# Seven more chunks of a SwiGLU FFN by Strassen's form: two of three column pieces inside one half, and a norm spread over three chunks

## The chip, the cores and the metric

The kernel runs as one program on the 8 cores of one Trainium2 chip. Each core works on its own tokens and reads the same weights; no core waits for another. The time is device microseconds of the slowest core.

## The reference

A two-layer trunk. Layer 0 is FFN, S5 mixer (a diagonal state space model with a GLU), FFN; layer 1 is FFN, gated convolution, FFN; every block is residual and stands behind an RMSNorm, and a last RMSNorm ends the trunk. There are four FFNs (f = 0 to 3), each with D = 1024 and a hidden width of 4096:

```python
for i in range(DEPTH):                                        # DEPTH = 2
    x = x + 0.5 * _ffn_half(x, norm_g[i, 0], ffn_w_gate_up[i, 0], ffn_w_down[i, 0])
    h = _rmsnorm(x, norm_g[i, 1])
    ...                                                       # m: S5 mixer (i = 0), gated conv (i = 1)
    x = x + m.astype(x.dtype)
    x = x + 0.5 * _ffn_half(x, norm_g[i, 2], ffn_w_gate_up[i, 1], ffn_w_down[i, 1])
y = _rmsnorm(x, final_norm_g)
```

`_ffn_half` is RMSNorm, gate and up projections, silu(gate) * up, and the down projection.

## The kernel before, in words

Channels lie on the 128 partitions and tokens on the columns. A core has 2176 token columns in two halves h = 0, 1 of 1088 each; x stays on chip in float32 (`x[:, h, ct, :]`, eight channel tiles ct). A half is worked on in three column pieces, `PC`: 408, 408 and 272. A chunk (f, c, h) is one eighth of an FFN's hidden width for one half: four hidden blocks j of 128, for each of which, and for each column piece n, `pe_acc` makes a gate group (8 matmuls, K = 1024) and an up group (8); then 24 down groups (`DOWN`: 8 output tiles m by 3 pieces, 4 matmuls each) are added to x. That is 192 + 96 matmuls in a chunk. f = 1 is layer 0's last FFN; its half 1 is the chunks (1, 0, 1) to (1, 7, 1), one after another, after (1, 7, 0).

Every engine runs its own instruction list, written out by hand in one order for all; semaphores tie the lists together. TensorE (PE) runs the groups. ScalarE (ACT) takes silu of each gate group into one of four `tmp` buffers (`act_silu`, L1455). VectorE (DVE) multiplies it with the up group (`dve_hid`, L1711) and adds each down group to x (`dve_add`, L1721). GpSimd (POOL) issues the DMA of each weight piece (`pool`, L826; 512 KB in HBM, cast to 16 bits on the way) into one of `NWBF` = 5 buffers, as soon as PE has ended the piece five earlier; four gate/up pieces and two down pieces make a chunk. PSUM has eight banks: six (`MAINB`) go round in `_number`, each group waiting for what last read its bank; two are for side work.

Between the groups there are slots, `slot_of(f, c, h, u)`, u = 0 to 11 in a chunk, where side work goes. The norm of the next layer for a half is one: ACT squares x tile by tile as the last chunk's additions end (`act_square`, L1358), POOL adds the squares up (`pool_add`, L863), PE sums over the partitions with a matrix of ones (`pe_norm`, L954, slots 3 and 5), ACT takes Ln and Exp (`act_norm`, L1429 and L1433, slot 4), DVE multiplies x by the weight and the factor in 24 operations (`dve_norm`, L1683). For norm (3, 0) they stand in chunks (1, 0, 1) and (1, 1, 1), kind "slow"; for norm (3, 1) in chunk (2, 0, 0). The end state of the S5 scan is made in slots of (1, 3, 1) (`dve_states`).

f = 2 and 3 have a joint pass (`pe_series`, JC) that treats the two halves of tokens as the two columns of a 2x2 block product and K as the two rows: Strassen's form with seven products of K = 512 for eight. `pe_unit` runs the products P1 to P7 over pieces of 364 or 360 columns; P1 and P2 share a bank (A), P6, P7 and P4 another (B), P5 and P3 a third (C), and the partial results are made between them: T1 (ACT copies P1, L1369), U2 (L1763), U3 (L1767), C22 (L1770), C21 (L1784), H1 (L1787), C12 (L1790), H2 (L1799) on DVE, two Silu on ACT (L1373, L1383). POOL makes four sums of weight blocks per piece (`pool_sums`, L849 to L854), and DVE eight differences of inputs (`dve_tsum`, L1738) into `sb_T`. A piece serves three units there.

Of the kernel before, what the change touches and what calls it, by code (L numbers as in the profile page):

```python
# [62 lines left out]
class Kernel:  # L63


    def __init__(self):
        nc = bass.Bass("TRN2", target_bir_lowering=False, dynamic_dma_scratch_size=4096)
        self.nc = nc
        self._dram()
        self._sbuf()  # L70
        self._sems()
        self._number()
# [43 lines left out]
    def _sbuf(self):  # L116
# [116 lines left out]
    def _sems(self):  # L233
# [70 lines left out]
    def _number(self):  # L304
        self.gneed = []
        self.gbank = []
        self.bank_last = {}
        self.nbank = 0
        self.xc = {}
        self.xlast = {}  # L310
# [132 lines left out]
        def ffn_last(base):
# [28 lines left out]
        def conv(h):  # L472
# [149 lines left out]
    def slot_of(f, c, h, u):  # L622
# [216 lines left out]
    def pool_sums(self, i):  # L839
# [130 lines left out]
    def pe_slot(self, kind, arg, s):  # L970
# [373 lines left out]
    def act_square(self, k, h, m):  # L1344
# [113 lines left out]
    def act_ffn(self, f, c, h):  # L1458
        if (f, c, h) == LAST:
            return self.act_ffn_last()  # L1460
        A = self.nc.scalar
        for j in range(4):
            for n in range(3):
# [222 lines left out]
    def dve_slot(self, kind, arg, s):  # L1686
# [37 lines left out]
    def dve_tsum(self, f, q):  # L1724
# [632 lines left out]
```

## Time and profile before

| | us |
|---|---|
| median of 3 runs | 3373.93 |
| lowest and highest of them | 3221.63, 3774.78 |
| profiled execution, slowest core | 3220.15 |
| its span, first to last instruction | 3219.1 |
| spans of the eight cores | 3216.6 to 3219.1 |
| granted clock of TensorE, all cores | 0.999 |
| PE, DVE, ACT, POOL busy | 99%, 69%, 24%, 19% |

The profile is one execution, read on its slowest core. "Busy" of an engine is the time in which at least one of its instructions ran. The chain of waits goes back from the last instruction, at each step to what released it. Times in the trace are us from the span's start. Matmuls overlap in the array, so one that starts every 0.15 us is shown with a duration of 0.32; what counts is the distance of the starts.

### The profile page before, as it was taken

To read this page: it belongs to the slowest core of one execution; us is meant where nothing else is said; L and a number is where in the kernel's file an instruction comes from. 1 tells how busy PE (TensorE), PEld (TensorE's weight loads), DVE (VectorE), ACT (ScalarE), POOL (GpSimd) and SP (SyncE) were. 2 spreads that over 40 slices of the span, in tenths; PEclk is the share of its full clock that TensorE was granted. 3 is DMA by queue.
4 is the path that set the end of the run, shared out by engine and by line. 5 is a ranking of instruction groups with operands and counts; after the bars stand their busy time and mean duration, and the time that the engine had idled before them with its cause. 6 is when DMAs were issued, how large, how long until landed. Compare 5 with 4: busy or idle time off the path is not lost.

```text
span 3219.1 us, 64306 instructions; the slowest of 8 cores (3216.6 to 3219.1 us)
## 1 busy us (share of the span) xinstructions
PE 3187.2 (99%) x21116; PEld 2026.1 (63%) x21116; DVE 2227.3 (69%) x4759; ACT 785.7 (24%) x1488; POOL 615.1 (19%) x633
## 2 busy tenths in 40 slices
PE   8999999999999999999999999999999999999998
PEld 6666666666666666666666666666666666666665
DVE  7777677765677755544368888885767578888646
ACT  4222322223222224111122222221311222222123
POOL 0001300002200013000024222212221232222020
PEclk9999999999999999999999999999999999999999
DMA  8755677664577643444443222222443432222245
GB/s 181 159 100 92 116 153 135 118 113 87 100 140 133 109 82 62 79 74 74 78 68 53 40 40 39 39 40 44 75 81 64 73 67 40 40 41 40 47 68 148
DMA packets 187535, 268.39 MB, mean 83 GB/s; under 512 B 96464, under 2 KB 132944, under 8 KB 187216
## 3 DMA queue, kind: packets, MB, share of 16 engines
q0 software_dynamic: 53136, 192.47, 36.2%
q1 hardware_dynamic: 132448, 69.58, 8.6%
q8 instruction: 183, 3.00, 0.4%
q10 hardware_dynamic: 1632, 2.23, 0.3%
q14 instruction: 136, 1.11, 0.1%
HBM read 428.71 MB, written 30.06 MB: 143 GB/s over the span
## 4 chain that ended last, share of the span: by engine, by line
PE 93%; POOL 3%; DVE 2%; issue 1%; DMA 1%; ACT 1%; SPq 0%; DVEq 0%; ACTq 0%; POOLq 0%
PE ps L966 45%; PE ps L1025 18%; PE ps L1127 17%; PE ps L1044 10%; POOL sb_rstd L863 2%; PE ps L1272 2%; DVE sb_xnh L1683 1%; DMA sb_x<-xT 1%; PE ps L1092 0%; PE ps L1216 0%; PE ps L1229 0%; PE ps L1193 0%; POOL sb_ssum L863 0%; DVE sb_x L1721 0%; PE ps L954 0%
## 5 line engine op out<-in xcount | busy, mean ns | idle before, releaser
L966 PE MATMUL ps<-sb_xnh,sb_wh 128*128 128x408 f16 (+1 forms) x8064 | 1262.6, 317 | 0.6 <-ACT sb_tmp L1455 0.6
L966 PEld LDWEIGHTS ps<-sb_xnh,sb_wh 128*128 128x128 f16 x8064 | 782.7, 98 | 448.0 <-issue 3.3
L1711 DVE TENSOR_TENSOR sb_hid<-ps,sb_tmp 128x408 bf16<-128x408 f32 (+1 forms) x504 | 267.6, 534 | 616.6 <-PE ps L966 483.7
L1127 PE MATMUL ps<-sb_hid,sb_wbf 128*128 128x408 bf16 (+1 forms) x3936 | 613.0, 317 | 6.6 <-DVE sb_x L1721 6.5
L1455 ACT ACTIVATE sb_tmp<-ps 128x408 f32<-128x408 f32 (+1 forms) x504 | 234.6, 472 | 1293.3 <-PE ps L966 1283.9
L1721 DVE SCALAR_TENSOR_TENSOR sb_x<-ps,sb_x 128x408 f32<-128x408 f32 (+1 forms) x1008 | 495.3, 530 | 74.8 <-PE ps L1127 43.2
L1127 PEld LDWEIGHTS ps<-sb_hid,sb_wbf 128*128 128x128 bf16 x3936 | 383.9, 98 | 228.9 <-issue 11.3
L826 POOL DMA_DIRECT2D sb_wh<-wpc x212 | 115.4, 545 | 1876.2 <-PE ps L966 843.5
L1044 PE MATMUL ps<-sb_hidj,sb_wbf 128*128 128x364 bf16 (+1 forms) x2112 | 326.5, 317 | 1.1 <-DVE sb_x L1809 1.1
L1809 DVE SCALAR_TENSOR_TENSOR sb_x<-ps,sb_x 128x364 f32<-128x364 f32 (+1 forms) x528 | 278.7, 534 | 40.6 <-DVE sb_x L1809 4.3
L966 PE MATMUL ps<-sb_xn,sb_wbf 128*128 128x408 bf16 (+1 forms) x1920 | 296.7, 317 | 1.5 <-DVE sb_ze L2049 1.5
L1025 PE MATMUL ps<-sb_T,sb_sum 128*128 128x364 f16 (+1 forms) x1584 | 286.5, 317 | 0.0
L1044 PEld LDWEIGHTS ps<-sb_hidj,sb_wbf 128*128 128x128 bf16 x2112 | 205.9, 98 | 120.0 <-issue 1.8
L966 PEld LDWEIGHTS ps<-sb_xn,sb_wbf 128*128 128x128 bf16 x1920 | 187.3, 98 | 109.3 <-issue 2.5
L1025 PEld LDWEIGHTS ps<-sb_T,sb_sum 128*128 128x128 f16 x1584 | 154.5, 98 | 89.1 <-issue 0.9
L1025 PE MATMUL ps<-sb_xnh,sb_wh 128*128 128x364 f16 (+1 forms) x1056 | 205.4, 317 | 0.3 <-ACT sb_t L1369 0.2
L826 POOL DMA_DIRECT2D sb_wbf<-wpc x152 | 83.5, 551 | 605.5 <-PE ps L966 431.7
L863 POOL TENSOR_TENSOR sb_rstd<-sb_rstd,sb_sq 128x1088 f32<-128x1088 f32 x72 | 179.9, 2499 | 54.0 <-ACT sb_sq L1358 47.5
L1369 ACT ACTIVATE sb_t<-ps 128x364 f32<-128x364 f32 x132 | 62.5, 473 | 391.5 <-PE ps L1025 308.0
L1025 PEld LDWEIGHTS ps<-sb_xnh,sb_wh 128*128 128x128 f16 x1056 | 102.8, 98 | 59.8 <-issue 0.9
L1358 ACT ACTIVATE sb_sq<-sb_x 128x1088 f32<-128x1088 f32 x84 | 92.3, 1107 | 98.0 <-POOL sb_rstd L863 55.3
L1373 ACT ACTIVATE sb_sg<-ps 128x364 f32<-128x364 f32 x132 | 62.5, 473 | 181.0 <-DVE ps L1784 173.8
(210 smaller groups left out, 2497.0 us busy)
## 6 DMA issues: line engine op xcount, KB each, us to landing
sb_wh<-wpc POOLq DMA_DIRECT2D x212, 512.0 KB, 6.2
sb_wbf<-wpc POOLq DMA_DIRECT2D x152, 512.0 KB, 7.6
sb_cs<-w_cs SPq DMA_DIRECT2D x20, 408.0 KB, 6.8
sb_x<-xT SPq DMA_DIRECT2D x8, 544.0 KB, 15.2
w_xs<-sb_xn SPq DMA_DIRECT2D x16, 272.0 KB, 6.9
sb_U<-w_xs SPq DMA_DIRECT2D x128, 34.0 KB, 3.9
sb_xn<-w_ys SPq DMA_DIRECT2D x128, 34.0 KB, 5.6
yT<-sb_x SPq DMA_DIRECT2D x8, 544.0 KB, 10.4
```

The lines of the kernel that those rows point to most:

```text
L826: G.dma_start(out=dst[p % NWBF][:, :], in_=self.d_wpc[self.piece_src[p]]).then_inc(self.ld_w[p % NWBF], 16)
L863: G.tensor_tensor(out[:, :], self.rstd[:, :], self.sq[m % 2][:, :], ALU.add).then_inc(self.p_acc, 1)
L966: mm = T.matmul(self.bank(g)[:, 0:nsz], w[:, k, :], xn[:, h, k, n0:n0 + nsz], start=(k == 0), stop=(k == KT - 1))
L1025: mm = T.matmul(self.bank(g)[:, 0:psz], lhs[:, k, :], rhs[:, k, p0:p0 + psz], start=(nm in ("P1", "P6", "P5") and k == 0), stop=(k == 3), ...
L1044: mm = T.matmul(self.bank(g)[:, 0:psz], wv[kk // 2][:, kk % 2, m * 128:(m + 1) * 128], self.hidj[:, kk, p, h, 0:psz], start=(kk == 0), sto ...
L1127: mm = T.matmul(self.bank(g)[:, 0:nsz], wv[kk // 2][:, kk % 2, m * 128:(m + 1) * 128], self.hid[:, kk, n0:n0 + nsz], start=(kk == 0), stop ...
L1272: mm = T.matmul(self.bank(g)[:, 0:nsz], wv[:, k, m % 2 * 128:m % 2 * 128 + 128], self.zg[:, k, n0:n0 + nsz], start=(k == 0), stop=(k == KT ...
L1358: A.activation(dst[:, :], self.x[:, h, m, :], AF.Square).then_inc(self.a_sq, 1)
L1455: A.activation(self.tmp[u % 4][:, 0:nsz], self.bank(self.g[("gate", f, c, h, j, n)])[:, 0:nsz], AF.Silu).then_inc(self.a_t, 1)
L1711: V.tensor_tensor(self.hid[:, j, n0:n0 + nsz], self.bank(self.g[("up", f, c, h, j, n)])[:, 0:nsz], self.tmp[u % 4][:, 0:nsz], ALU.mult).th ...
L1721: V.scalar_tensor_tensor(self.x[:, h, m, n0:n0 + nsz], self.bank(self.g[("down", f, c, h, m, n)])[:, 0:nsz], 0.5, self.x[:, h, m, n0:n0 + ...
L1809: V.scalar_tensor_tensor(self.x[:, h, m, p0:p0 + psz], self.bank(self.g[("down", f, c, h, m, p)])[:, 0:psz], 0.5, self.x[:, h, m, p0:p0 + ...
```

## The change

The chunks (1, 1, 1) to (1, 7, 1) (`HALF`) make gate and up of column pieces 0 and 1 by Strassen's form, with the two pieces (408 columns each) as the two columns of the block product: seven products of four matmuls each in place of 32 matmuls. Column piece 2 (272) stays as it was. One unit is one hidden block j, 28 units in all, and each takes its own weight piece. The unit's order on PE is P1, P6, gate of piece 2, P2, P7, P5, up of piece 2, P4, P3; a unit takes five banks. POOL makes the four weight sums for each unit. The eight input differences (`sb_hT`) are made by DVE in chunk (1, 0, 1). The down groups of these chunks go in the order `HDOWN`, with piece 2 of four output tiles first.

Norm (3, 0) is moved by one chunk: its PE and ACT parts from slots 3 to 5 of (1, 0, 1) to those of (1, 1, 1), its 24 DVE operations one to a slot from slot 6 of (1, 1, 1) to slot 5 of (1, 3, 1). The five parts of `dve_states` go into the down phases of (1, 2, 1) to (1, 6, 1). The DMA scratch is doubled, and the ring of banks starts anew after a joint pass.

```diff
+HALF = [(1, c, 1) for c in range(1, 8)]
+HUNITS = [(f, c, h, j) for f, c, h in HALF for j in range(4)]
+HP = 408
+HDOWN = ([(0, 2), (1, 2), (2, 2), (3, 2), (0, 0), (1, 0), (0, 1), (1, 1), (2, 0), (2, 1), (3, 0), (3, 1)]
+         + [(m, n) for m in range(4, KT) for n in range(3)])
-        nc = bass.Bass("TRN2", target_bir_lowering=False, dynamic_dma_scratch_size=4096)
+        nc = bass.Bass("TRN2", target_bir_lowering=False, dynamic_dma_scratch_size=8192)
...
+        def ffn_half(f, c, h, base):
+            for j in range(4):
+                w = HUNITS.index((f, c, h, j))
+                piece(("gu", f, c, h, j), base + j)
+                u = self.tu[("hid", f, c, h, j, 2)] = len(self.tu)
+                A, need = hopen()
+                hproduct(w, "P1", need, A)
+                B, need = hopen()
+                hproduct(w, "P6", need, B)
+                group(("gate", f, c, h, j, 2), self.a_t, u + 1)
+                hproduct(w, "P2", (self.a_hw, self.haw[(w, "T1")]), A)
+                hproduct(w, "P7", (self.d_hw, self.hdw[(w, "U2")]), B)
+                C, need = hopen()
+                hproduct(w, "P5", need, C)
+                group(("up", f, c, h, j, 2), self.d_t, u + 1)
+                hproduct(w, "P4", (self.d_hw, self.hdw[(w, "U3")]), B)
+                hproduct(w, "P3", (self.d_hw, self.hdw[(w, "C22")]), C)
+                self.bank_last[A] = (self.a_hw, self.haw[(w, "C11")])
+                self.bank_last[B] = (self.d_hw, self.hdw[(w, "H1")])
+                self.bank_last[C] = (self.d_hw, self.hdw[(w, "H2")])
...
+            ring = [self.ring[(self.nbank + i) % MAINB] for i in range(MAINB)]
+            early = [b for b in ring if b not in (B, C)] + [B]
+            self.ring = [C] + early[3:] + early[:3]
+            self.nbank = 0
+            for i, (m, n) in enumerate(HDOWN):
+                group(("down", f, c, h, m, n), self.d_x, add(f, c, h, m, n), early[i % 5] if i < 8 else None)
...
+        for w, (f, c, h, j) in enumerate(HUNITS):
+            p = self.piece[("gu", f, c, h, j)] + 1
+            if w >= NSUM:
+                p = max(p, self.piece[("gu", *HUNITS[w - NSUM])] + NWBF)
+            self.at_piece.setdefault(p, []).append(("half", w))
...
-        if (f, c, h) == (1, 3, 1):
-            return ("states", None, u)
-        if (f, h) == (1, 1) and c < 2:
-            return ("slow", (3, 0), c * 12 + u)
+        if (f, c, h) == (1, 0, 1):
+            return ("hts", None, u)
+        if (f, h) == (1, 1) and c in (1, 2, 3):
+            return ("slow", (3, 0), (c - 1) * 12 + u)
...
+    def pool_hsums(self, w):
+        G = self.nc.gpsimd
+        P = self.piece[("gu", *HUNITS[w])]
+        if w == 0:
+            G.wait_ge(self.d_hT, 8)
+        if w >= NSUM:
+            G.wait_ge(self.pe_grp, self.done("hP3", w - NSUM))
+        G.wait_ge(self.ld_w[P % NWBF], 16 * (P // NWBF + 1))
...
+        G.tensor_tensor(s[:, 0], a[:, 2], a[:, 3], ALU.add).then_inc(self.p_hs, 1)
+        G.tensor_tensor(s[:, 2], a[:, 0], a[:, 2], ALU.subtract).then_inc(self.p_hs, 1)
+        G.wait_ge(self.p_hs, 4 * w + 1)
+        G.tensor_tensor(s[:, 1], s[:, 0], a[:, 0], ALU.subtract).then_inc(self.p_hs, 1)
+        G.wait_ge(self.p_hs, 4 * w + 3)
+        G.tensor_tensor(s[:, 3], a[:, 1], s[:, 1], ALU.subtract).then_inc(self.p_hs, 1)
...
+    def pe_ffn_half(self, f, c, h):
...
+            self.pe_hproduct(w, "P1")
+            T.wait_ge(self.p_hs, 4 * w + 4)
+            if w == 0:
+                T.wait_ge(self.d_hT, 8)
+            self.pe_hproduct(w, "P6")
+            self.pe_acc(self.g[("gate", f, c, h, j, 2)], wv[:, 0], h, 2, half=True)
+            self.pe_hproduct(w, "P2")
+            self.pe_hproduct(w, "P7")
+            self.pe_hproduct(w, "P5")
+            self.pe_acc(self.g[("up", f, c, h, j, 2)], wv[:, 1], h, 2, half=True)
+            self.pe_hproduct(w, "P4")
+            self.pe_hproduct(w, "P3")
+            for n in range(3):
+                self.pe_slot(*self.slot_of(f, c, h, j * 3 + n))
...
+    def act_half(self, w):
+        A = self.nc.scalar
+        i = w % 2
+        A.wait_ge(self.pe_grp, self.done("hP1", w))
+        if w >= 2:
+            A.wait_ge(self.d_hw, self.hdw[(w - 2, "C21")])
+        else:
+            A.wait_ge(self.d_hT, 8)
+        A.activation(self.ht1[i][:], self.bank(self.g[("hP1", w)])[:, 0:HP], AF.Copy).then_inc(self.a_hw, 1)
+        if HUNITS[w][3] > 0:
+            self.act_half2(w - 1)
+        self.act_silu(*HUNITS[w], 2)
+        A.wait_ge(self.pe_grp, self.done("hP2", w))
+        if w >= 2:
+            A.wait_ge(self.d_hw, self.hdw[(w - 2, "H1")])
+        A.activation(self.hsg[i][:], self.bank(self.g[("hP2", w)])[:, 0:HP], AF.Silu).then_inc(self.a_hw, 1)
+        if HUNITS[w][3] == 3:
+            self.act_half2(w)
...
+                A.wait_ge(self.d_x, self.xv(f, c, h, m, 1 if (f, c, h) in HALF and m < 4 else 2))
...
-            if 6 <= s < 12:
-                self.dve_norm(arg[0], arg[1], range(2 * (s - 6), 2 * (s - 5)))
-            elif s >= 12:
-                self.dve_norm(arg[0], arg[1], range(s, s + 1))
+            if 6 <= s < 30:
+                self.dve_norm(arg[0], arg[1], range(s - 6, s - 5))
...
+    def dve_ffn_half(self, f, c, h):
...
+            V.wait_ge(self.pe_grp, self.done("hP6", w))
+            V.wait_ge(self.a_hw, self.haw[(w, "T1")])
+            V.tensor_tensor(u2, b6, t1, ALU.add).then_inc(self.d_hw, 1)
+            if j > 0:
+                self.dve_half2(w - 1)
+            self.dve_slot(*self.slot_of(f, c, h, j * 3))
+            V.wait_ge(self.pe_grp, self.done("hP7", w))
+            V.tensor_tensor(u3, b6, t1, ALU.add).then_inc(self.d_hw, 1)
+            V.wait_ge(self.pe_grp, self.done("hP5", w))
+            V.wait_ge(self.d_hw, self.hdw[(w, "U3")])
+            V.tensor_tensor(u3, b5, u3, ALU.add).then_inc(self.d_hw, 1)
+            self.dve_hid(f, c, h, j, 2)
+            self.dve_slot(*self.slot_of(f, c, h, j * 3 + 1))
+            V.wait_ge(self.pe_grp, self.done("hP4", w))
+            V.tensor_tensor(b6, b6, t1, ALU.add).then_inc(self.d_hw, 1)
+            V.wait_ge(self.d_hw, self.hdw[(w, "C21")])
+            V.wait_ge(self.a_hw, self.haw[(w, "C11")])
+            V.tensor_tensor(self.hid[:, j, 0:HP], b6, sg, ALU.mult).then_inc(self.d_hw, 1)
+            V.wait_ge(self.pe_grp, self.done("hP3", w))
+            V.wait_ge(self.d_hw, self.hdw[(w, "U2")])
+            V.tensor_tensor(b5, b5, u2, ALU.add).then_inc(self.d_hw, 1)
+            self.dve_slot(*self.slot_of(f, c, h, j * 3 + 2))
+        for i, (m, n) in enumerate(HDOWN):
+            if i == 2:
+                self.dve_half2(w)
+            if i == 14 and 2 <= c < 7:
+                self.dve_states(c - 2)
+            self.dve_add(f, c, h, m, n)
```

The results of a unit in order: T1 and S2 (`act_half2`) on ACT; U2, H2 of the unit before (`dve_half2`), U3, C22, the product of piece 2, C21, H1 and C12 on DVE.

## Rows read from the trace of the kernel before

**Rows 1.** The page: span, first line of part 1, and the chain's shares by engine.

```profile
span 3219.1 us, 64306 instructions; the slowest of 8 cores (3216.6 to 3219.1 us)
...
PE 3187.2 (99%) x21116; PEld 2026.1 (63%) x21116; DVE 2227.3 (69%) x4759; ACT 785.7 (24%) x1488; POOL 615.1 (19%) x633
...
PE 93%; POOL 3%; DVE 2%; issue 1%; DMA 1%; ACT 1%; SPq 0%; DVEq 0%; ACTq 0%; POOLq 0%
```

**Rows 2.** The chain of waits in order of time: start us, length us, what.

```profile
257.25 2.76 PE ps L966 x16
...
1310.13 29.49 PE ps L966 x192
1339.63 14.75 PE ps L1127 x96
...
1605.07 14.75 PE ps L1127 x96
1619.81 10.13 PE ps L966 x64
...
1876.03 51.61 PE ps L1025 x336
```

**Rows 3.** Table by stretch: stretch, length, engines' busy us (instructions), PEclk, DMA share, GB/s.

```profile
1310.00:1620.00 310.00, 310.00 (x2021) 197.44 (x2019) 141.29 (x277) 45.96 (x90) 30.48 (x46) 1.00 0.43 74
1795.00:1846.00 51.00, 51.00 (x334) 32.44 (x333) 42.98 (x83) 16.39 (x35) 16.49 (x18) 1.00 0.30 53
```

**Rows 4.** Timeline, a unit of the joint pass: start, length, instruction, idle before.

```profile
1876.80 0.47 ACT L1369 ACTIVATE sb_t<-ps 128x364 f32<-128x364 f32 x1 [30.23 <-PE ps L1025]
...
1877.44 0.54 DVE L1763 TENSOR_TENSOR sb_u<-ps,sb_t 128x364 f32<-128x364 f32 x1 [0.70 <-ACT sb_t L1369]
...
1878.70 0.54 DVE L1787 TENSOR_TENSOR sb_hidj<-ps,sb_sg 128x364 bf16<-128x364 f32 x1 [0.17 <-DVE ps L1784]
```

**Rows 5.** Groups by line and shape, VectorE: busy us, mean ns, idle before.

```profile
L1721 DVE SCALAR_TENSOR_TENSOR sb_x<-ps,sb_x 128x408 f32<-128x408 f32 x672 | 380.3, 580 | 73.6 <-PE ps L1127 42.9 <-DVE sb_x L1721 0.9 <-DVE sb_ms_re L2199 0.2
...
L1711 DVE TENSOR_TENSOR sb_hid<-ps,sb_tmp 128x408 bf16<-128x408 f32 x336 | 194.8, 582 | 477.5 <-PE ps L966 419.2 <-ACT sb_tmp L1455 58.2
...
L1721 DVE SCALAR_TENSOR_TENSOR sb_x<-ps,sb_x 128x272 f32<-128x272 f32 x336 | 142.6, 431 | 1.3 <-DVE sb_x L1721 0.9 <-PE ps L1127 0.2
...
L1683 DVE SCALAR_TENSOR_TENSOR sb_xnh<-sb_x,sb_small,sb_rstd 128x408 f16<-128x408 f32 x112 | 68.2, 635 | 0.0
```

**Rows 6.** Timeline, GpSimd in the joint pass: a DMA issue and the last sum.

```profile
1820.04 0.53 POOL L826 DMA_DIRECT2D sb_wbf<-wpc  x1 [6.57 <-PE ps L1025]
...
1824.10 1.16 POOL L854 TENSOR_TENSOR sb_sum<-sb_wh,sb_sum 128x512 f16<-128x512 f16 x1
```

**Rows 7.** Timeline of chunk (1, 0, 1): norm matmuls of (3, 0) and ScalarE.

```profile
1275.22 0.65 PE L954 MATMUL ps<-sb_ssum,sb_onesr 128*128 128x408 f32 x2 [0.86 <-POOL sb_ssum L863]
...
1277.95 1.28 ACT L1429 ACT_TABLE_LOAD   x1
...
1279.24 0.91 ACT L1429 ACTIVATE sb_rstd<-ps 128x408 f32<-128x408 f32 x2
...
1281.02 1.28 ACT L1433 ACTIVATE sb_rstd<-sb_rstd 128x408 f32<-128x408 f32 x3
```

**Rows 8.** Timelines of VectorE and GpSimd at 1691 and at 746 us.

```profile
1691.58 1.65 DVE L1738 TENSOR_TENSOR sb_T<-sb_xnh,sb_T 128x2176 f16<-128x2176 f16 x1
...
1692.05 2.20 POOL L852 TENSOR_TENSOR sb_sum<-sb_sum,sb_wh 128x512 f16<-128x512 f16 x1
...
746.21 2.50 POOL L863 TENSOR_TENSOR sb_rstd<-sb_rstd,sb_sq 128x1088 f32<-128x1088 f32 x1
...
746.32 2.70 DVE L2024 SCALAR_TENSOR_TENSOR sb_x<-sb_tmp,sb_x 128x272 f32<-128x272 f32 x1
```

**Rows 9.** Timeline at the end of chunk (1, 7, 1): first square, last addition on GpSimd.

```profile
1609.08 1.11 ACT L1358 ACTIVATE sb_rstd<-sb_x 128x1088 f32<-128x1088 f32 x1 [4.39 <-DVE sb_x L1721]
...
1627.21 2.49 POOL L863 TENSOR_TENSOR sb_ssum<-sb_rstd,sb_sq 128x1088 fp32r<-128x1088 f32 x1
```

More of the change, by code:

```diff
@@ L225, in _sbuf @@
         o[0] = off
+        self.hT = place("sb_hT", [128, 4, 4, HP], F16)
+        self.hsums, self.ht1, self.hu2, self.hu3, self.hsg = [], [], [], [], []
+        for i in range(NSUM):
+            self.hsums.append(place("sb_hsum%d" % i, [128, 4, 4, 128], F16))
+        for i in range(2):
+            self.ht1.append(place("sb_ht1_%d" % i, [128, HP], F32))
+            self.hu2.append(place("sb_hu2_%d" % i, [128, HP], F32))
+            self.hu3.append(place("sb_hu3_%d" % i, [128, HP], F32))
+            self.hsg.append(place("sb_hsg_%d" % i, [128, HP], F32))
+        assert o[0] <= end, (o, end)
+        o[0] = off
         self.lastsq = place("sb_lastsq", [128, 2, KT, 408], F32R)
@@ L308, in _number @@
         self.nbank = 0
+        self.ring = list(range(MAINB))
         self.xc = {}
@@ L326, in group @@
             if b is None:
-                b = self.nbank % MAINB
+                b = self.ring[self.nbank % MAINB]
                 self.nbank += 1
@@ L441, in series @@
                         w += 1
+            self.ring = [(self.banks(w)[0] + i) % MAINB for i in range(MAINB)]
+            self.nbank = 0
         def ffn_last(base):
@@ L976, in pe_slot @@
             self.pe_s5(arg, s)
+    def pe_ffn_half(self, f, c, h):
+        T = self.nc.tensor
+        for j in range(4):
+            w = HUNITS.index((f, c, h, j))
+            P = self.piece[("gu", f, c, h, j)]
+            self.wait_piece(P)
+            wv = self.wh[P % NWBF][:, :].rearrange("p (h k c) -> p h k c", h=2, k=KT)
+            self.pe_hproduct(w, "P1")
[12 more added lines that the diff above has]
+                self.pe_slot(*self.slot_of(f, c, h, j * 3 + n))
+        P = self.piece[("dn", f, c, h, 0)]
+        self.wait_piece(P)
+        self.wait_piece(P + 1)
+        wv = [self.wbf[(P + i) % NWBF][:, :].rearrange("p (k c) -> p k c", k=2) for i in range(2)]
+        for m, n in HDOWN:
+            n0, nsz = PC[n]
+            if (m, n) == (0, 2):
+                T.wait_ge(self.d_t, self.tu[("hid", f, c, h, 3, 2)] + 1)
+            elif m == 0:
+                T.wait_ge(self.d_hw, self.hdw[(w, ("H1", "H2")[n])])
+            g = self.g[("down", f, c, h, m, n)]
+            self.open(g)
+            for kk in range(4):
+                mm = T.matmul(self.bank(g)[:, 0:nsz], wv[kk // 2][:, kk % 2, m * 128:(m + 1) * 128],
+                              self.hid[:, kk, n0:n0 + nsz], start=(kk == 0), stop=(kk == 3))
+            mm.then_inc(self.pe_grp, 1)
@@ new lines, in pe_hproduct @@
+    def pe_hproduct(self, w, nm):
+        T = self.nc.tensor
+        f, c, h, j = HUNITS[w]
+        P = self.piece[("gu", f, c, h, j)]
+        a = self.wh[P % NWBF][:, :].rearrange("p (b k c) -> p b k c", b=4, k=4)
+        s = self.hsums[w % NSUM]
+        x, t = self.xnh[:, h], self.hT
+        lhs, rhs = {"P1": (a[:, 0], x[:, 0:4, 0:HP]), "P2": (a[:, 1], x[:, 4:8, 0:HP]),
+                    "P3": (s[:, 3], x[:, 4:8, HP:2 * HP]), "P4": (a[:, 3], t[:, 3]), "P5": (s[:, 0], t[:, 0]),
+                    "P6": (s[:, 1], t[:, 1]), "P7": (s[:, 2], t[:, 2])}[nm]
+        g = self.g[("h" + nm, w)]
+        self.open(g)
+        for k in range(4):
+            mm = T.matmul(self.bank(g)[:, 0:HP], lhs[:, k, :], rhs[:, k, :],
+                          start=(nm in ("P1", "P6", "P5") and k == 0), stop=(k == 3), skip_group_check=True)
+        mm.then_inc(self.pe_grp, 1)
@@ L1358, in act_square, with act_half2 @@
         A.activation(dst[:, :], self.x[:, h, m, :], AF.Square).then_inc(self.a_sq, 1)
+    def act_half(self, w):
[4 more added lines that the diff above has]
+            A.wait_ge(self.d_hw, self.hdw[(w - 2, "C21")])
+        else:
+            A.wait_ge(self.d_hT, 8)
[9 more added lines that the diff above has]
+            self.act_half2(w)
+    def act_half2(self, w):
+        A = self.nc.scalar
+        v = self.bank(self.g[("hP3", w)])[:, 0:HP]
+        A.wait_ge(self.d_hw, self.hdw[(w, "C12")])
+        A.activation(v, v, AF.Silu).then_inc(self.a_hw, 1)
     def act_series(self, f):
@@ L1698, in dve_slot @@
             self.dve_s5(arg, s)
-        elif kind == "states":
-            self.dve_states(s)
+        elif kind == "hts" and 3 <= s < 11:
+            self.dve_htsum(s - 3)
         elif kind == "tsum" and 3 <= s < 11:
@@ L1740, in dve_series, with dve_half2 @@
+    def dve_half2(self, w):
+        V = self.nc.vector
+        j = HUNITS[w][3]
+        V.wait_ge(self.a_hw, self.haw[(w, "S2")])
+        V.wait_ge(self.d_hw, self.hdw[(w, "C22")])
+        V.tensor_tensor(self.hid[:, j, HP:2 * HP], self.bank(self.g[("hP5", w)])[:, 0:HP], self.hu3[w % 2][:],
+                        ALU.mult).then_inc(self.d_hw, 1)
     def dve_series(self, f):
```

80 lines of the change are left out of this document (75 added, 5 removed).

## The prediction, made before the kernel ran

> **What bounds the kernel now.** I read the page's span, busy shares and chain first: TensorE (PE) is busy 99% of 3219.1 us and carries 93% of the chain that ended last [rows 1]. So the question is what happens to the stretch that is edited. In the chain of waits each of its seven chunks is one unbroken 29.49 us piece of gate and up (192 matmuls) and one of 14.75 us (96 down matmuls), from 1310.13 to 1619.81 us: 309.7 us, 44.24 a chunk, with no wait in it [rows 2]. The table by stretch says the same: PE busy all 310 us at granted clock 1.00, the upper of the two levels (2.4 GHz); VectorE (DVE) 141, ScalarE (ACT) 46, GpSimd (POOL) 30 [rows 3]. Matmul columns set the time here, and DVE has room, if not everywhere.
>
> A matmul of 408 columns costs 2.76/16 = 0.173 us, and since 192 in the mix 408, 408, 272 take 29.49 us, one of 272 costs 0.115. Does a Strassen product cost more per matmul? The joint pass has them: 336 in 51.61 us, 0.1536 each at a mean of 362.7 columns, just as in 29.49/192 [rows 2]. No extra price.
>
> **Saved.** Per hidden block (a "unit") two column pieces cost 32 matmuls of 408 columns; seven products of four cost 28. Four saved x 28 units x 0.1725 = **19.3 us**. A unit is now 28 x 0.1725 + 16 x 0.115 = 6.68 us of PE.
>
> **The round trips inside a unit** (times from the start of P1, PE unstalled): P1 ends 0.69, P6 1.38, gate piece 2.30, P2 2.99, P7 3.69, P5 4.38, up piece 5.30, P4 5.99, P3 6.68. P2 waits for T1, P7 for U2, P4 for U3, P3 for C22. In the joint pass ACT starts 0.15 us after a product's slot is over (P1 there 1876.03 to 1876.65 [rows 2], T1 1876.80), DVE 0.17 after ACT, a dependent DVE pair has a 0.17 gap, one ACT pass is 0.47 at 364 columns [rows 4]; I take 0.5 at 408, and 0.15 from DVE back to PE. DVE costs 0.58 per PSUM operation of 408 columns, an addition 0.57 (408) and 0.42 (272), a norm operation 0.61 [rows 5]. T1 is ready at 1.4 and needed at 2.30; U2 at 2.3 for 2.99; U3 at 4.6 for 5.30; C22 at 5.3 for 5.99. Each has over 0.6 us. Without a slot's work DVE does 7 x 0.58 + 0.43 = 4.5 us in 6.68. I price these waits at 0; if the cover fails it is 28 times whatever is missing (a rival).
>
> **Down.** HDOWN starts with the four 272-column groups, 1.8 us, hiding the last H1 and H2: after C12 at 1.4 us past the last P3, two additions and H2 end at about 2.8, needed at 3.2. Banks come round in order. 24 additions are 16 x 0.57 + 8 x 0.42 = 12.5 of 14.75 us, so the state step moved there (two operations of 512 columns, about 0.8 each by the norm row) fits at 0; what comes late is an addition, with five other banks free. SP's stores of the states wait for it three and a half chunks longer; nobody waits for these stores before the conv layer.
>
> **POOL.** One sum set in the joint pass takes from its DMA issue at 1820.04 to 1825.26: 5.2 us [rows 6]. Units 2 and 3 of a chunk have theirs released at the end of the unit before last, so 6.68 + 0.69 = 7.4 us: 2.1 spare, cost 0. Those of units 0 and 1 run a down phase ahead. The DMA issues behind a set move by up to 5 us; a piece is asked for at least three units (20 us) before use, so 0. The first set waits for the eight new difference operations (two of 408 columns each, both inputs in SBUF) near the end of chunk 0, 15 us before its use: 0. The doubled DMA scratch and the reset of the bank ring at a series' end: 0; I see no wait there that they would add or take.
>
> **Norm of the next layer, three parts.**
> (a) It leaves chunk 0. There PE stood 0.86 us before the norm matmuls until POOL's last addition ended [rows 7], and a matmul's shown end lies behind its slot, so **1.0 us gained**; its matmuls (0.6) only move. The earlier hold by ACT's squares stays.
> (b) In chunk 1 ACT's part comes after unit 1: table load 1.28, three Ln (two are 0.91) 1.3, three Exp 1.28 [rows 7], all ahead of the next T1. In chunk 0 six banks and four buffers covered that; now P2 waits for T1. From P1's start T1 ends near 4.1, P2 starts at 4.25 in place of 2.30: 1.95. Then the reload for Silu (1.28) makes S2 and so H2 late: 0.37 before the up piece, 0.19 at P4, 0.3 in the next unit. **2.9 us lost**. The low end is 2.0 (P2 alone); the high end 4.2, if the Copy of T1 wanted a table too. On a table switch the rows show 1.28 us and the next activation 0.01 later (1277.95, 1279.24 [rows 7]). The Trainium skill (ScalarE: Activation LUTs, "What ACT_TABLE_LOAD costs") puts a drain of about 1.38 us on top, 2.66 for a switch; by it the two switches would lose some 2.8 more, the total being near 3213. The row decides.
> (c) The 24 norm operations go one to a slot over eight units (units 2 and 3 of chunk 1, all of chunk 2, units 0 and 1 of chunk 3). DVE then does 4.5 + 1.7 plus gaps of 0.3, 6.5 of 6.68 us: 0.2 spare. And POOL now works beside it. The trace shows what that does when both read two SBUF operands: beside DVE differences a POOL sum took 2.20 us for 1.16 [rows 6, 8]; a 272-column DVE operation took 2.70, where an addition of that size takes 0.43, beside a POOL addition of 2.50 [rows 5, 8]. Norm operations have two SBUF inputs; in the joint pass nothing like them ran beside sums. POOL sums run in units 1, 2 and 3 from 0.7 to 5.4 us and at the start of down; the first slot (about 3.3) and the last of the unit before (about 1.6) fall in it, the middle one (5.9) behind. So two norm operations per unit each wait 0 to 1.15, 0.57 in the mean: 1.15, less the 0.2 spare, and less a part that falls into waits: I take 0.8 for each of the six contended units, 4.8, and 0.5 at each of two starts of down where DVE is late with the first additions: **5.8 us lost**. Ends: 0.5 (nothing meets), and 6 x 2.3 + 2.3 = 16 (each waits a whole sum). This is the Trainium skill's rule (SBUF — State Buffer, "Who interferes with whom") that a DVE instruction with two SBUF inputs and a GpSimd instruction that reads SBUF shut each other out for a whole instruction. By that rule the middle of these ends holds, by the plain durations the low one.
>
> **End of chunk 7.** ACT's squares follow the additions, POOL's seven additions follow the squares and end at 1629.70; PE reaches the norm matmuls at 1629.94 [rows 2, 9], so the slack is nil. HDOWN finishes m = 0 in its seventh group (from the fifth), with H2 in front. From the start of down: C12 1.4, then (0,2), (1,2), H2, (2,2), (3,2), (0,0), (1,0), (0,1) end at about 5.15; squares 5.3 and 6.4, POOL from 7.6. Now the first square is at 4.0 [rows 9] and POOL starts at 6.3. **1.35 us lost** (ends 0.5 and 2).
>
> **Sum.** 19.3 + 1.0 - 2.9 - 5.8 - 1.35 = 10.3 us. The profiled execution took 3220.15 us (span 3219.1): **3210 us**, 0.3% less. Of the three runs shown the lowest, 3221.63, agrees with it; the median, 3373.93, lies 154 higher, and my figure stands at the level of the profiled execution. Low end of all terms: 20.3 - 2.0 - 0.5 - 0.5 = 17.3, 3203. High end: 20.3 - 4.2 - 16 - 2 = -1.9, 3222.
>
> **Rivals.**
> *A, nothing meets.* Norm operations and sums miss each other, or fp32 ones don't block: 3204. For it: the norm operations of 408 columns average 0.635 us now [rows 5], unstretched; against it: in that pass POOL computed nothing beside them, and the 2.70 us case is fp32. 10%.
> *B, the sums come late.* If in the contended units each sum takes the 2.2 us of rows 8, a set is 4 x 2.2 + 0.6 = 9.4 against 7.4: PE waits 2.0 before P6 in six units, 12 in place of 4.8: 3217. This is the same rule of the skill with POOL as the one shut out; it needs a norm operation per sum, and there are two for four. 12%.
> *C, DVE's answers set the pace in all 28 units* (slower than before). PE would wait at P7 or P4 each time because T1, U2, H2, U3 stand in one line over two in-order queues. With 0.8 us per unit: 3210 + 22 = 3232. It eats the gain from 0.37 us per unit. For it: both queues are in order, and behind each waiting instruction stand three others; against: the joint pass, fuller on DVE (43 of 51 us [rows 3]), doesn't stall, and here each trip has 0.6 us or more. 8%.
> *D, the change does not do what it says*, for instance waits in chunks 4 to 7 that I don't see, or the reordered ring costing at each down: about 3220 give or take 5. 8%.
> My own case has 62%.
>
> **Range.** 3200 to 3226: A, B, D and the bounds are in it, most of C is out. A measurement of this kernel tells about 2% (64 us) from no change; no case here reaches it. Faster by over 2%: 0.02; within 2%: 0.95; slower by over 2%: 0.03.
>
> **What the profile after would show.** In chunks 4 to 7, 41.5 us per chunk, with PE unbroken. In chunk 1 one wait of about 2 us of PE for ACT's T1 and small ones after. In chunks 1 to 3 norm operations and sums longer than 0.61 and 1.15, and PE waiting for DVE, near 1 us per unit; chunk 2 about 45 us. At the end of chunk 7 PE waiting about 1.3 us for POOL. Chunk 0 shorter by 1. I am wrong if chunks 4 to 7 hold waits (C, D), if norm operations stay at 0.6 (A), or if PE waits for POOL's sums (B).

## The result and the profile after

The changed kernel took 3236.35 us, the median of 20 runs (lowest 3232.89), the kernel before 3220.65 beside it; the ratio is 1.0045, 95% interval 1.0029 to 1.0061. I had forecast 3210 and a range of 3200 to 3226: it went the other way. In some executions, of the experiments too, some cores had a lower granted clock than the others, so where an interval is wide I also name the times of those in which no core had one. The columns of the views are those explained above; line numbers are the new kernel's (L1145 a product of the new form, L1080 its plain groups, L1127 its down groups, L1887 the norm operations, L963 to L968 POOL's sums, L1969 U2).

The page after, against [rows 1], has 112 matmuls fewer and a longer span:

```profile
span 3232.1 us, 64849 instructions; the slowest of 8 cores (3228.5 to 3232.1 us)
...
PE 3179.5 (98%) x21004; PEld 2018.0 (62%) x21004; DVE 2329.3 (72%) x4907; ACT 799.7 (25%) x1516; POOL 742.1 (23%) x745
```

The chain of waits gives the chunks, against [rows 2] (a down phase or a first product marks each):

```profile
1308.23 1.38 PE ps L1145 x8
...
1362.58 1.38 PE ps L1145 x8
...
1419.84 1.38 PE ps L1145 x8
...
1451.75 14.75 PE ps L1127 x96
1466.50 1.38 PE ps L1145 x8
...
1493.23 14.75 PE ps L1127 x96
...
1617.81 0.48 PE ps L1127 x4
...
1643.53 0.65 PE ps L1068 x2
```

and the table by stretch, chunks 1, 2, 3 and then 4 to 7:

```profile
1308.20:1362.60 54.40, 47.33 (x278) 28.47 (x276) 38.08 (x63) 12.61 (x24) 21.49 (x22) 0.91 0.35 59
1362.60:1419.80 57.20, 47.11 (x273) 27.96 (x272) 46.92 (x71) 7.66 (x16) 21.54 (x22) 0.91 0.32 56
1419.80:1466.50 46.70, 41.84 (x274) 26.47 (x272) 38.65 (x66) 7.66 (x16) 21.51 (x22) 1.00 0.39 68
1466.50:1632.60 166.10, 166.10 (x1090) 106.42 (x1089) 118.71 (x233) 36.02 (x69) 84.13 (x83) 1.00 0.46 81
```

Chunks 4 to 7 are what the sum of matmuls says: 41.5 us each (from down phase to down phase 1451.75 to 1493.23, 41.48), TensorE (PE) unbroken. Chunks 1, 2 and 3 take 54.35, 57.26 and 46.66: 12.9, 15.8 and 5.2 too many. The account against the kernel before: 19.3 saved, 1.8 saved in chunk 0 (44.66 for 46.5), 33.8 lost in chunks 1 to 3, 0.8 lost behind chunk 7 (the norm matmuls at 1643.53 stand 25.7 us after the start of that down phase, 24.9 before): +13.5 us, and the spans differ by 13.0.

Where it goes shows in the timelines of chunk 3, one for each engine (VectorE, GpSimd, TensorE):

```profile
1427.41 0.58 DVE L1987 TENSOR_TENSOR ps<-ps,sb_hu 128x408 f32<-128x408 f32 x1
1427.90 3.38 DVE L1887 SCALAR_TENSOR_TENSOR sb_xnh<-sb_x,sb_small,sb_rstd 128x272 f16<-128x272 f32 x1
1431.20 0.57 DVE L1969 TENSOR_TENSOR sb_hu<-ps,sb_ht 128x408 f32<-128x408 f32 x1
```

```profile
1427.61 1.16 POOL L963 TENSOR_TENSOR sb_hsum<-sb_wh 128x512 f16<-128x512 f16 x1
1428.73 1.15 POOL L964 TENSOR_TENSOR sb_hsum<-sb_wh 128x512 f16<-128x512 f16 x1
1429.84 1.14 POOL L966 TENSOR_TENSOR sb_hsum<-sb_hsum,sb_wh 128x512 f16<-128x512 f16 x1
1431.12 1.18 POOL L968 TENSOR_TENSOR sb_hsum<-sb_wh,sb_hsum 128x512 f16<-128x512 f16 x1
```

```profile
1431.92 1.54 PE L1145 MATMUL ps<-sb_hT,sb_hsum 128*128 128x408 f16 x8 [2.40 <-DVE sb_hu L1969]
```

A norm operation of half a microsecond starts 0.3 us into POOL's first sum and ends 0.3 us after the third, at the one place where POOL stands still, 0.14 us between L966 and L968. (The code has a semaphore wait between L964 and L966 too, but it is met by then and makes no gap.) U2 stands behind the norm operation in DVE's queue, and P7 waits 2.40 us for U2. PE's waits over the three chunks:

```profile
PE ps L1145 <- DVE sb_hu L1969: 14.6, 6, 2.5
...
PE ps L1127 <- DVE sb_x L1923: 5.5, 2, 2.8
```

(us in total, times, longest.) Six norm operations make P7 wait for U2. Two stand in the last unit of a chunk, where the first additions of the down phase are behind them. It is not all norm operations; the groups by shape over the three chunks say which:

```profile
L1887 DVE SCALAR_TENSOR_TENSOR sb_xnh<-sb_x,sb_small,sb_rstd 128x272 f16<-128x272 f32 x8 | 27.2, 3396 | 0.0
...
L1887 DVE SCALAR_TENSOR_TENSOR sb_xnh<-sb_x,sb_small,sb_rstd 128x408 f16<-128x408 f32 x16 | 10.1, 631 | 0.0
```

The eight of 272 columns are just those in the third slot of a unit, after C12, when POOL's next set has been let go; the other sixteen, of 408 columns, are as in [rows 5]. Shape and place are one here, so the runs had to part them.

### The profile page after: what moved, and what is told of

It is laid out like the page before. It is cut to its first block, busy times and chain, and to the rows that moved or that the text cites. A ratio compares the mean times of both kernels' runs of the same rounds, so it can differ in the third digit from the quotient of the medians.

```text
span 3232.1 us, 64849 instructions; the slowest of 8 cores (3228.5 to 3232.1 us)
## 1 busy us (share of the span) xinstructions
PE 3179.5 (98%) x21004; PEld 2018.0 (62%) x21004; DVE 2329.3 (72%) x4907; ACT 799.7 (25%) x1516; POOL 742.1 (23%) x745
## 3 DMA queue, kind: packets, MB, share of 16 engines
q14 instruction: 141, 1.16, 0.1%
## 4 chain that ended last, share of the span: by engine, by line
PE 93%; DVE 2%; issue 2%; POOL 1%; ACT 1%; DMA 1%; SPq 0%; DVEq 0%; ACTq 0%; POOLq 0%
PE ps L1080 41%; PE ps L1196 18%; PE ps L1300 14%; PE ps L1215 10%; PE ps L1145 4%; PE ps L1127 3%; PE ps L1445 2%; POOL sb_rstd L977 1%; DVE sb_xnh L1887 1%; DMA sb_x<-xT 1%; PE ps L1389 0%; PE ps L1263 0%; DVE sb_hid L1913 0%; PE ps L1402 0%; PE ps L1366 0%
## 5 line engine op out<-in xcount | busy, mean ns | idle before, releaser
L1080 PE MATMUL ps<-sb_xnh,sb_wh 128*128 128x408 f16 (+1 forms) x7168 | 1118.6, 315 | 0.6 <-ACT sb_tmp L1655 0.6
L1080 PEld LDWEIGHTS ps<-sb_xnh,sb_wh 128*128 128x128 f16 x7168 | 696.5, 98 | 389.9 <-issue 5.5
L1913 DVE TENSOR_TENSOR sb_hid<-ps,sb_tmp 128x408 bf16<-128x408 f32 (+1 forms) x448 | 235.1, 528 | 476.5 <-PE ps L1080 347.7
L1300 PE MATMUL ps<-sb_hid,sb_wbf 128*128 128x408 bf16 (+1 forms) x3264 | 508.5, 317 | 6.7 <-DVE sb_x L1923 6.5
L1655 ACT ACTIVATE sb_tmp<-ps 128x408 f32<-128x408 f32 (+1 forms) x448 | 206.1, 467 | 1046.2 <-PE ps L1080 1033.9
L1300 PEld LDWEIGHTS ps<-sb_hid,sb_wbf 128*128 128x128 bf16 x3264 | 318.1, 98 | 191.4 <-issue 11.3
L1080 PE MATMUL ps<-sb_xn,sb_wbf 128*128 128x408 bf16 (+1 forms) x1920 | 296.7, 317 | 1.4 <-DVE sb_ze L2316 1.3
L1080 PEld LDWEIGHTS ps<-sb_xn,sb_wbf 128*128 128x128 bf16 x1920 | 187.3, 98 | 109.3 <-issue 2.4
L1196 PEld LDWEIGHTS ps<-sb_xnh,sb_wh 128*128 128x128 f16 x1056 | 102.9, 98 | 59.7 <-issue 0.9
L1887 DVE SCALAR_TENSOR_TENSOR sb_xnh<-sb_x,sb_small,sb_rstd 128x408 f16<-128x408 f32 x168 | 113.6, 726 | 0.0
```

What stands on the lines that cost most here:

```text
L1080: mm = T.matmul(self.bank(g)[:, 0:nsz], w[:, k, :], xn[:, h, k, n0:n0 + nsz], start=(k == 0), stop=(k == KT - 1))
L1196: mm = T.matmul(self.bank(g)[:, 0:psz], lhs[:, k, :], rhs[:, k, p0:p0 + psz], start=(nm in ("P1", "P6", "P5") and k == 0), stop=(k == 3), ...
L1300: mm = T.matmul(self.bank(g)[:, 0:nsz], wv[kk // 2][:, kk % 2, m * 128:(m + 1) * 128], self.hid[:, kk, n0:n0 + nsz], start=(kk == 0), stop ...
L1655: A.activation(self.tmp[u % 4][:, 0:nsz], self.bank(self.g[("gate", f, c, h, j, n)])[:, 0:nsz], AF.Silu).then_inc(self.a_t, 1)
L1887: V.scalar_tensor_tensor(dst[:, h, ct, n0:n0 + nsz], self.x[:, h, ct, n0:n0 + nsz], self.gvec[:, k, ct:ct + 1], self.rstd[:, n0:n0 + nsz], ...
L1913: V.tensor_tensor(self.hid[:, j, n0:n0 + nsz], self.bank(self.g[("up", f, c, h, j, n)])[:, 0:nsz], self.tmp[u % 4][:, 0:nsz], ALU.mult).th ...
```

## The experiments

Theory 1: POOL keeps a read path that it shares with DVE through a run of sums without a gap, and an operation of DVE with two SBUF inputs, started beside the first, stands behind the whole run. Rival 2: DVE is overfull in these units, whatever POOL does. Rival 3: the norm's move costs by itself (chunk 1's part on PE and ACT, and the clock).

**e1: a gap after every sum**

```diff
         G.tensor_tensor(s[:, 0], a[:, 2], a[:, 3], ALU.add).then_inc(self.p_hs, 1)
-        G.tensor_tensor(s[:, 2], a[:, 0], a[:, 2], ALU.subtract).then_inc(self.p_hs, 1)
         G.wait_ge(self.p_hs, 4 * w + 1)
+        G.tensor_tensor(s[:, 2], a[:, 0], a[:, 2], ALU.subtract).then_inc(self.p_hs, 1)
+        G.wait_ge(self.p_hs, 4 * w + 2)
```

> The changed kernel, with a semaphore wait between every two of POOL's four weight sums in a set (before only the third and fourth waited). Theory 1 (POOL keeps the shared read side through a run of back-to-back sums and gives it up only where it waits; the eight third-slot norm operations of 3.4 us stood behind three sums): each of them waits for one sum at most, so 1.0 to 1.8 us long, PE's waits at P7 shrink from 2.5 to under 0.5 us, and the time comes down from 3233-3236 to 3205-3212 us. Rival 2 (POOL and DVE shut each other out for the whole set whatever the gaps, or DVE is simply overfull in these units): the norm operations stay near 3.4 us, or PE waits elsewhere, and the time stays above 3228.

Measured: four executions at 3209.26 to 3211.24 us; with three more at 3230.70 to 3233.02 the ratio is 0.9994 (0.9969 to 1.0020). The lines are read on core 0 (granted clock 0.999). The third-slot operations by shape, and one of them with the sums and the next operations beside it, in the timelines (POOL's third sum is L967 here):

```profile
L1888 DVE SCALAR_TENSOR_TENSOR sb_xnh<-sb_x,sb_small,sb_rstd 128x272 f16<-128x272 f32 x8 | 9.0, 1121 | 0.0
```

```profile
1333.19 1.23 DVE L1888 SCALAR_TENSOR_TENSOR sb_xnh<-sb_x,sb_small,sb_rstd 128x272 f16<-128x272 f32 x1
...
1335.32 0.63 DVE L1888 SCALAR_TENSOR_TENSOR sb_xnh<-sb_x,sb_small,sb_rstd 128x408 f16<-128x408 f32 x1
...
1332.95 1.16 POOL L963 TENSOR_TENSOR sb_hsum<-sb_wh 128x512 f16<-128x512 f16 x1
1334.25 1.18 POOL L965 TENSOR_TENSOR sb_hsum<-sb_wh 128x512 f16<-128x512 f16 x1
1335.58 1.39 POOL L967 TENSOR_TENSOR sb_hsum<-sb_hsum,sb_wh 128x512 f16<-128x512 f16 x1
```

1121 ns for 3396: with the gap of 0.14 us, DVE gets through behind the sum in progress (1332.95 to 1334.11; DVE ends 1334.42). A gap between sums of the same length and number took 23 us off the kernel. Rival 2 has no reason for it. The next norm operation, at 1335.32, starts as the second sum ends and is not stretched; this time the sum behind it is, 1.39 us for 1.16. What is left of 3209 against 3205 below is in part that each third slot is still some 0.6 us late: on core 0 PE waits 1.4 us in six P7s and 1.1 at two starts of down.

**e2: one SBUF input**

```diff
+            rs = self.rstd[:, n0:n0 + nsz]
+            if (k, h) == (3, 0):
+                rs = self.bbank(self.bg[("norm", 3, 0, 1)])[:, 0:nsz]
...
-                                   self.rstd[:, n0:n0 + nsz], ALU.mult, ALU.mult).then_inc(self.d_norm, 1)
+                                   rs, ALU.mult, ALU.min if (k, h) == (3, 0) else ALU.mult).then_inc(self.d_norm, 1)
```

> The changed kernel, with the second tensor of the 24 norm operations of (3, 0) read from PSUM in place of SBUF (the square sums themselves, with min in place of the second multiply, so that this norm is left out of the computation): same number, size and place of DVE operations, but one SBUF input each. Theory 1 (two SBUF inputs against POOL's reads): all 24 near 0.45 to 0.65 us although sums run beside them, PE's waits of 2.5 us gone, 3203-3206 us (3233 less 29.6 of the 33.8 us that chunks 1 to 3 took over 41.48 each; 4.2 belong to the norm on PE and ACT). Rival 2 (DVE overfull with 6.5 of 6.68 us of work per unit): waits of PE stay at about 1 us per unit, 3215 or more.

Measured: 3205.53, 3205.83, 3205.91 us; ratio 0.9933 (0.9864 to 1.0002). This kernel leaves the norm's factor out; `bbank` is the side bank in PSUM with the square sums. The groups of that norm by shape:

```profile
L1890 DVE SCALAR_TENSOR_TENSOR sb_xnh<-sb_x,sb_small,ps 128x408 f16<-128x408 f32 x16 | 10.1, 629 | 0.0
...
L1890 DVE SCALAR_TENSOR_TENSOR sb_xnh<-sb_x,sb_small,ps 128x272 f16<-128x272 f32 x8 | 3.9, 488 | 0.0
```

Same places, same sizes, the same number of operations on DVE, and the 272-column ones are back at 488 ns. So the second SBUF input is needed for the hold, and DVE's load, which I had put at 6.5 of 6.68 us a unit, does no harm: rival 2 falls.

**e3: only the middle slot**

```diff
-        if (f, h) == (1, 1) and c in (1, 2, 3):
+        if (f, h) == (1, 1) and c >= 1:
...
-            if 6 <= s < 30:
-                self.dve_norm(arg[0], arg[1], range(s - 6, s - 5))
+            o, r = divmod(s, 3)
+            if r == 1 and 2 <= o < 26:
+                self.dve_norm(arg[0], arg[1], range(o - 2, o - 1))
```

> The changed kernel, with the 24 norm operations of (3, 0) only in the middle slot of a unit (after the product of piece 2), one per unit from unit 2 of chunk 1 to unit 1 of chunk 7, where POOL's sums should be over. Theory 1: no norm operation above 0.65 us, PE unbroken from chunk 2 on, granted clock 1.00 there, 3203-3205 us. If POOL's sums still reach into the middle slot, single operations above 1 us and 3206 or more. Rival 3 (the loss is chunk 1's norm on PE and ACT with the clock it costs, not DVE): 3225 or more.

> e3_mid once more, for its time beside the kernel before: 3205.5 us (two of its executions had 3205.49 and 3206.19), 0.995 to 0.996 of the kernel before, and a trace in which PE's one wait in the seven chunks is the one at the norm in chunk 1, about 4 us with the slow matmuls behind it.

Measured: 3205.49 and 3206.19 us the first time, with 3230.39 beside them and so a wide interval (0.9979, 0.9939 to 1.0018), and the second time 3204.43 to 3204.71, ratio 0.9951 (0.9931 to 0.9970). The norm operations of the second one:

```profile
L1887 DVE SCALAR_TENSOR_TENSOR sb_xnh<-sb_x,sb_small,sb_rstd 128x408 f16<-128x408 f32 x16 | 10.1, 634 | 0.0
L1887 DVE SCALAR_TENSOR_TENSOR sb_xnh<-sb_x,sb_small,sb_rstd 128x272 f16<-128x272 f32 x8 | 4.1, 512 | 0.0
```

With two SBUF inputs and the same sums, but out of their way, nothing stretches. The kernel leaves nothing out and needs no more operations: this is the repair.

**e4: as e3, with PE's and ACT's parts of the norm back in chunk 0**

```diff
-            return ("hts", None, u)
+            return ("hts", (3, 0), u)
...
-        if kind in ("norm", "slow"):
+        if kind in ("norm", "hts"):
             self.pe_norm(arg[0], arg[1], s)
...
-        if kind in ("norm", "slow"):
+        if kind in ("norm", "hts"):
             self.act_norm(arg[0], arg[1], s)
...
-            if 6 <= s < 30:
-                self.dve_norm(arg[0], arg[1], range(s - 6, s - 5))
+            o, r = divmod(s, 3)
+            if r == 1 and o < 24:
+                self.dve_norm(arg[0], arg[1], range(o, o + 1))
```

> As e3_mid, but PE's and ACT's parts of norm (3, 0) are back in slots 3 to 5 of chunk 0 as in the kernel before, and the 24 DVE operations are in the middle slots from unit 0 of chunk 1 on. Theory 1 with my reading of chunk 1 (the norm there costs 4.2 us: the third norm matmul waits 1.8 for a side bank, P2 waits for T1, and the clock is low for the next products; in chunk 0 it cost 1.9): 2.3 us less than e3_mid, 3200-3202 us, 0.6% under the kernel before. Rival: chunk 0 holds the norm no better beside the difference operations, then the same as e3_mid.

Measured: 3202.80 us (3201.89 to 3204.06), ratio 0.9943 (0.9925 to 0.9961), faster than the kernel before by more than the interval and than the changed one, 0.8 us above my 3200 to 3202. The table by stretch for chunk 0 and for most of chunks 1 to 7:

```profile
1263.00:1311.30 48.30, 47.16 (x305) 29.73 (x304) 23.99 (x48) 14.72 (x24) 24.69 (x19) 1.00 0.42 66
1311.30:1590.00 278.70, 278.70 (x1832) 178.62 (x1830) 208.94 (x409) 53.56 (x112) 141.27 (x146) 1.00 0.48 81
```

PE is busy for all of 278.7 us. Against e3 the time is 2.7 us less than its 3205.49 and 1.6 less than its 3204.43; in the chains of waits chunks 0 and 1 together take 87.8 us here and 90.5 in e3 (second time), again 2.7. That is the norm's stay in chunk 1. What it cost there shows in the timeline of e3 (second time) at the end of unit 1:

```profile
1321.77 0.69 PE L1068 MATMUL ps<-sb_ssum,sb_onesr 128*128 128x408 f32 x2
1324.30 0.37 PE L1068 MATMUL ps<-sb_ssum,sb_onesr 128*128 128x272 f32 x1 [1.84 <-ACT sb_rstd L1629]
1324.60 1.52 PE L1145 MATMUL ps<-sb_xnh,sb_wh 128*128 128x408 f16 x4
1325.91 1.57 PE L1145 MATMUL ps<-sb_hT,sb_hsum 128*128 128x408 f16 x4
1327.28 1.47 PE L1080 MATMUL ps<-sb_xnh,sb_wh 128*128 128x272 f16 x8
1328.58 0.85 PE L1145 MATMUL ps<-sb_xnh,sb_wh 128*128 128x408 f16 x4
```

The third norm matmul needs the side bank of the first, which ACT empties only after its table load; there are two side banks. Before, a slot lay between. And P1 and P6 behind it show 1.52 and 1.57 us for their four matmuls, where an undisturbed one shows 0.85: the lower clock. P2, at 1328.58, follows the gate piece with no wait for T1.

**e5: all 24 in the third slot**

```diff
-        if (f, h) == (1, 1) and c in (1, 2, 3):
+        if (f, h) == (1, 1) and c >= 1:
...
-            if 6 <= s < 30:
-                self.dve_norm(arg[0], arg[1], range(s - 6, s - 5))
+            o, r = divmod(s, 3)
+            if r == 2 and 2 <= o < 26:
+                self.dve_norm(arg[0], arg[1], range(o - 2, o - 1))
```

> As e3_mid, but the 24 norm operations stand one per unit in the third slot (after C12), from unit 2 of chunk 1 to unit 1 of chunk 7, where a set of POOL sums has just been let go. The changed kernel has 8 there, and those are the 8 that took 3.4 us. Theory 1: now all 24, of 408 and of 272 columns alike, take 3.2 to 3.7 us, PE waits 2 to 3 us behind each, and from e3_mid's 3205 the time goes up by 24 x 2.5 = 60 us if the clock holds and by 24 x 3.7 = 89 if it falls as in chunks 1 and 2: 3265-3295 us. Rival (the 3.4 us come from the 272-column shape, or from two norm operations per contended unit plus a full DVE): no or few long operations, under 3215.

Measured: 3298.47 us (3297.83 to 3298.88), ratio 1.0242 (1.0219 to 1.0265), 3 us over my range. By shape:

```profile
L1887 DVE SCALAR_TENSOR_TENSOR sb_xnh<-sb_x,sb_small,sb_rstd 128x408 f16<-128x408 f32 x16 | 60.0, 3751 | 0.0
L1887 DVE SCALAR_TENSOR_TENSOR sb_xnh<-sb_x,sb_small,sb_rstd 128x272 f16<-128x272 f32 x8 | 28.7, 3589 | 0.0
```

Both shapes stretch now, by 3.1 us each. The place decides, not the size, and not how many norm operations a unit has: here it is one, as in e3. The 24 third-slot operations cost 94 us over e3 (3298.47 against 3204.71), where the changed kernel's eight cost 28 (3233.14): 3.9 and 3.6 each, near enough in proportion.

**e6: the spread alone, without the new form**

```diff
-HALF = [(1, c, 1) for c in range(1, 8)]
+HALF = []
...
+            if i == 14 and (f, h) == (1, 1) and 2 <= c < 7:
+                self.dve_states(c - 2)
```

> The spread of the norm alone: slots, difference operations and states as in the changed kernel, but all eight chunks by plain matmuls (no Strassen form, no POOL sums there). Theory 1: the norm operations stay at 0.5 to 0.64 us and the seven chunks at 44.24 us with PE unbroken, within 3 us of the kernel before, 3218-3223 us; the loss needs both parts of the change. Rival 3 (moving the norm costs by itself): 3225 or more.

Measured: 3219.06 us, ratio 0.9996 (0.9983 to 1.0009). The chain of waits has the chunks of before:

```profile
1352.56 29.49 PE ps L1080 x192
1382.06 14.75 PE ps L1300 x96
1396.80 29.49 PE ps L1080 x192
```

The norm's move is free by itself (rival 3 falls for all but the 2.7 us above), and e3 and e4 show that the new form without the overlap brings what it should. Only both together lose.

## Why the prediction was wrong, point by point

**The saving, right.** 19.3 us from 112 matmuls, no extra price of a product, no wait inside a unit for T1, U2, U3 or C22, the down order, the sums of 5.2 us in time, the late DMA issues, the states: all of it shows in the 41.5 us of chunks 4 to 7. D and C did not occur, nor B: PE never waited for a sum.

**(c) the 24 norm operations, the step that failed.** The mechanism was named, the size was not. I took that DVE would get its turn at the end of the sum in progress, "each wait 0 to 1.15, 0.57 in the mean", and my high end, "each waits a whole sum", was no bound: the run held DVE for three. Measured: eight operations 2.9 us too long (27.2 us for 8 x 0.49), not twelve by 0.57. The first-slot ones, which I had counted, were not touched: the sums beside them were over, most often because a held operation stood in front of them in DVE's queue and had waited the run out (1432.19 against the last sum's end at 1432.30 in chunk 3). PE's waits behind the eight are 20.1 us; together with the clock they cost 28 us (3233.1 to 3204.7), for my 5.8.

My reading of [rows 8] was no bound either. The addition of 2.70 us stood behind a single POOL instruction. The difference of 1.65 us did meet a run, as the sum before those rows shows:

```profile
1690.93 1.15 POOL L850 TENSOR_TENSOR sb_sum<-sb_wh 128x512 f16<-128x512 f16 x1
```

L850 ends and L852 starts with no gap (1692.08, 1692.05), as L964 and L966 do. But here DVE got its turn between the two: it had started 0.65 us into L850, took 1.65 us for 1.28, and L852 took 2.20. The joint pass of the changed kernel has the same (L948, 2.19 us). So a run without a gap doesn't hold off every two-input operation of DVE. It held off all 8 norm operations here and all 24 of e5, fp32 ones that started in the first sum; the difference is a 16-bit one that started in the second. Which of the two parts them was not tried.

The Trainium skill (SBUF — State Buffer, "Who interferes with whom") has the two shut each other out for a whole instruction. e2 agrees that the second SBUF input is what matters (488 ns), and so does the sum of 1.39 us in e1; the third-slot rows go beyond it, as three instructions in a row held DVE for 3.4 us.

**The clock, left out.** I had every product at 0.1725 us a matmul. After most of the waits of chunks 1 and 2 PE ran at the lower of the two levels for a while. In the timeline of chunk 2, its second and third wait at P7:

```profile
1385.64 2.78 PE L1145 MATMUL ps<-sb_hT,sb_hsum 128*128 128x408 f16 x8 [2.46 <-DVE sb_hu L1969]
...
1396.63 1.54 PE L1145 MATMUL ps<-sb_hT,sb_hsum 128*128 128x408 f16 x8 [2.46 <-DVE sb_hu L1969]
```

Eight matmuls of 408 columns in 2.78 us are 0.35 each, 408 at 1.2 GHz; after the next wait of the same length, and after both of chunk 3, they took 1.54. The mean grant in chunks 1 and 2 was 0.91, in chunk 3 1.00. Chunk 3's two waits cost 5.2 us, 2.6 each; chunk 2's four cost 15.8, 3.9 each. So about 1.3 us an event in chunk 2, as a mean, is clock on top of the wait itself; PE's busy time there says the same, 47.1 us for 41.8 in chunk 3.

**(b) the norm in chunk 1.** I had 2.9 us and a high end of 4.2. The rows of e3 give about 3.8 besides the norm matmuls: 1.8 for the side bank, which I had not seen, and about 2.0 of slow clock. P2's wait for T1, my 1.95, did not come: PE's wait for the side bank had let ACT run ahead, and P2 started 4.1 us after P1 for 2.3 because P1, P6 and the gate piece ran at the lower clock. What I had for H2 and U3 did not come either. So the size was near, the path was not. The comparison of e3 with e4 (2.7 us) fits 3.8 less the 1.2 us that chunk 0 gives back. The table load took 1.28 us with the next activation at once behind it (1321.87 and 1323.16 in the changed kernel). So the row decided rightly, and not the drain of about 1.38 us that the Trainium skill (ScalarE: Activation LUTs, "What ACT_TABLE_LOAD costs") puts on top.

**(a) chunk 0.** 44.66 us for 46.5; with the 0.6 of moved matmuls 1.2 gained for my 1.0. **The end of chunk 7**: 0.8 lost for 1.35.

**The sum again** with what was measured: 3220.15 - 19.3 - 1.8 + 33.8 + 0.8 = 3233.7; the profiled execution took 3233.14.

**Chances.** Rival C ended on the right side, slower, with the wrong mechanism: all 28 units by 0.8 us, where it was eight events of 3.6. What I lacked was a rival with a longer hold.

## What to carry to other kernels

Before two-input SBUF work of VectorE is put beside GpSimd work, look at how long GpSimd works without a gap: that run, and not one instruction, is what the VectorE operation may stand behind, though not every one does. What is queued behind it on VectorE gives the price. A semaphore wait in the code helps only if it makes a gap. Moving such an operation half a unit, giving it a PSUM operand, or putting such a wait into GpSimd's run each took 23 us or more off here. And when a bound is taken from rows, check that the rows hold the case's longest form, not only its kind.

## What the runs showed of the hardware

A VectorE operation with two fp32 SBUF inputs of 0.49 us lasted 3.4 us when it started beside the first of three GpSimd sums of 1.15 us without a gap between them, and 1.12 us when each sum was followed by a gap of 0.14 us. With one of the inputs in PSUM it lasted 0.49 us beside the same run. A 16-bit one that started beside the second sum of such a run got in before the third, which then took 2.2 us. Waits of 2.4 us of TensorE left the clock at its upper level in chunk 3 and once in chunk 2, and not after the other two in chunk 2 (2.41 and 2.46 us); what parts them was not tried.
